# A new order for the steps of one shared schedule in a hybrid attention layer

### Which function is being tuned?

```python
proj = rms_norm(h, attn_norm_gain) @ w_in                 # (2048, 1024) @ (1024, 2304)
qa, ka, va, qb, kb, vb = jnp.split(proj, SPLITS, axis=-1) # 8 query heads and 2 key heads in A, 8 heads in B
qa = apply_partial_rope(rms_norm(qa, q_norm_a), cos, sin) # the same for ka, qb, kb
oa = banded_attention(qa, ka, va, 127, sinks_a)           # in blocks of 128 queries
ob = dilated_attention(qb, kb, vb)                        # (128,1), (512,4), (2048,16), mixed by their sums
h = h + jnp.concatenate([oa, ob], -1) @ w_out
h = h + jnp.square(jax.nn.relu(rms_norm(h, mlp_norm_gain) @ w_up)) @ w_down
```

### What does the change do?

The steps stay the same ones (but for the query gains of GpSimd's norm, now multiplied for two heads of each kind in one instruction, and for that norm's wait on the constants, now behind the product with the inverse root). Their places in the list change: attention items of group A of unit 0 go from gaps 17 to 25 to gaps 20 to 31, that is into unit 1; turns, weight products and splits around them move, in the first steps a read and a root go ahead of turns, and in the tail an empty filler goes ahead of the first scores. In the MLP phase VectorE's split of the first hidden values goes ahead of its split of a weight piece.

```diff
+FIRST_ITEMS = (20, 2 * (Q_TILES + TILES) + 5)
...
     steps += [("scale", 0), ("scale", 1), ("begin", 0), begin, ("begin", 1), ("warm", 30), rest, ("warm", 14), ("chunk", 0, 0)]
-    steps += [("piece", 0), ("piece", 1), ("warm", 4), ("squares", 0), turn_x(1)[0], ("squares", 1), ("x_inv", 0), ("chunk", 0, 1)]
+    steps += [("piece", 0), ("piece", 1), ("warm", 4), ("squares", 0), ("x_inv", 0), turn_x(1)[0], ("squares", 1), ("chunk", 0, 1)]
     steps += [turn_x(1)[1], ("chunk", 1, 0)]
     begin, rest = turn_x(2)
-    steps += [begin, ("read", 0), rest, ("x_inv", 1), ("weigh", 2), ("squares", 2), ("chunk", 1, 1)]
+    steps += [("read", 0), begin, rest, ("x_inv", 1), ("weigh", 2), ("squares", 2), ("chunk", 1, 1)]
     steps += [("squares", 3), ("chunk", 2, 0), ("read", 1)] + turn_x(3) + [("x_inv", 2), ("weigh", 3), ("chunk", 2, 1), ("piece", 2)]
-    steps += [("chunk", 3, 0), ("read", 2)] + turn_x(4) + [("squares", 4), ("constants",), ("weigh", 4), ("chunk", 3, 1), ("read", 3), ("piece", 3), ("x_inv", 3)]
+    steps += [("chunk", 3, 0), ("read", 2)] + turn_x(4) + [("squares", 4), ("weigh", 4), ("chunk", 3, 1), ("read", 3), ("piece", 3), ("x_inv", 3)]
     steps += [("chunk", 4, 0), ("weigh", 5), ("chunk", 4, 1)]
     halves = 2 * CHUNKS_U
     gaps = [[[] for _ in range(halves)] for _ in range(UNITS)]
     for u in range(UNITS):
         g = gaps[u]
-        norms = {5 if u == 0 else 6: ("q", u, 0), 18 if u == 0 else 13: ("k_b", u, 0), 21 + (u + 1 == UNITS): ("k_b", u, 4)}
+        norms = {5 if u == 0 else 6: ("q", u, 0), 15 if u == 0 else 13: ("k_b", u, 0), 21 + (u + 1 == UNITS): ("k_b", u, 4)}
         if u == 0:
-            for at, j in zip((2, 4, 6, 9, 11, 13), range(TURNED, TILES)):
+            for at, j in zip((2, 5, 7, 9, 11, 13), range(TURNED, TILES)):
                 g[at].append(("x_split", j))
                 g[at + 1].append(("squares", j))
             g[0] += [("piece", 4), ("read", CHUNKS_A - 1), ("norm", 0)]
-            g[1] += [("piece", 5), ("norm_root", 0), ("norm", 1)]
+            g[1] += [("piece", 5), ("norm_root", 0), ("norm", 1), ("constants",)]
             g[2].insert(0, ("norm_root", 1))
             for at, b in ((8, 4), (16, 5)):
                 g[at].append(("x_var", b))
                 g[at + 1].append(("x_root", b))
                 g[at + 2].append(("x_end", b))
-            g[13] += [("weigh", 6), ("weigh", 7)]
-            g[9] += turn_group("k_a", 0, 0)
-            g[11] += turn_group("k_a", 0, 3)
-            g[14].insert(0, *turn_group("q", 0, 0, 1))
-            spread(g, 17, 25, attention_beats(items(0, "a")))
+            g[17] += [("weigh", 6), ("weigh", 7)]
+            g[11] += turn_group("k_a", 0, 0)
+            g[13] += turn_group("k_a", 0, 3)
+            g[17].insert(0, *turn_group("q", 0, 0, 1))
+            spread(g + gaps[1], FIRST_ITEMS[0], FIRST_ITEMS[1], attention_beats(items(0, "a")))
         else:
             before = u - 1
             norms[1] = ("k_b", before, 8)
             g[1] += turn_group("k_b", before, 0)
-            g[3] += turn_group("k_b", before, 4)
-            g[0] += [("piece", 4 + 4 * u + b) for b in range(2)]
-            g[12 + (u + 1 == UNITS)] += turn_group("q", u, 0, 1)
+            g[6 if u == 1 else 3] += turn_group("k_b", before, 4)
+            for b in range(2):
+                g[1 + b if u == 1 else 0].append(("piece", 4 + 4 * u + b))
+            g[(14, 12, 13)[u - 1]] += turn_group("q", u, 0, 1)
             beats = attention_beats(items(before, "b") + items(u, "a"))
-            spread(g, 8, halves - 1, beats)
-            g[8] += turn_group("k_b", before, 8)
+            spread(g, 9 if u == 1 else 8, halves - 1, beats)
+            g[9 if u == 1 else 8] += turn_group("k_b", before, 8)
         for at, group in norms.items():
             g[at].insert(0 if u or at < 18 else len(g[at]), ("norm", GROUP_AT[group]))
             if u == 0 and at == 5:
@@ -298,12 +303,14 @@
             else:
                 g[at + 1].insert(0, ("norm_root", GROUP_AT[group]))
         if u + 1 < UNITS:
-            for k, at in enumerate((18, 19, 20)):
+            for k, at in enumerate((18, 20) if u == 0 else (18, 19, 20)):
                 g[at].append(("weigh", 8 + 4 * u + k))
-            gaps[u + 1][4].append(("weigh", 11 + 4 * u))
+            if u == 0:
+                gaps[1][9].append(("weigh", 10))
+            gaps[u + 1][10 if u == 0 else 4].append(("weigh", 11 + 4 * u))
             g[25] += turn_group("q", u, 0)
             for k in range(2):
-                g[((17, 19) if u == 0 else (3, 12))[k]].append(("piece", 6 + 4 * u + k))
+                g[((22, 24), (13, 15), (3, 12))[u][k]].append(("piece", 6 + 4 * u + k))
         else:
             for m in range(OUT_PIECES):
                 g[7 + 2 * m].append(("piece", IN_PIECES + m))
@@ -320,7 +327,7 @@
     early = IN_PIECES + OUT_PIECES
     beats = attention_beats(items(u, "b"))
     tail = [("turn_m", 0, 1), ("norm", GROUP_AT["k_b", u, 8]), ("turn_m", 1, 1), ("norm_root", GROUP_AT["k_b", u, 8])]
-    for filler in (turn_group("k_b", u, 4), [], beats.pop(0), beats.pop(0) + turn_group("k_b", u, 8), []):
+    for filler in (turn_group("k_b", u, 4), [], [], beats.pop(0), beats.pop(0) + turn_group("k_b", u, 8)):
         tail += [out[0].pop(0)] + filler
     tail.append(out[0].pop(0))
     b00, b10, b01, b11 = items(u, "b")
@@ -330,10 +337,10 @@
         tail += beat
         if k == 0:
             tail.append(out[0].pop(0))
+        if k == mixed + 1:
+            tail.append(("turn_m", 0, 2))
         if k in EARLY_BEATS:
             tail.append(("piece", early + EARLY_BEATS.index(k)))
-        if k == mixed + 1:
-            tail.append(("turn_m", 0, 2))
         if k == mixed + 2:
             tail += [out[0].pop(0), ("h", 0)]
         elif k > scored and len(out[1]) > 1:
@@ -836,9 +843,6 @@
                 heads = nt * per
                 first = raw_slot(kind, t0)
                 qk = raw[:, first:first + heads, :]
-                if n == 0:
-                    pool.wait_ge(consts_ready, 1)
-                    pool.wait_ge(rope_done, 1)
 
                 wait(pool, qk_ready, n)
 
@@ -849,14 +853,19 @@
                 link(nc.gpsimd.tensor_scalar(tmp, tmp, -0.5, 1.5, ALU.mult, ALU.add))
                 link(nc.gpsimd.tensor_tensor(inv, tmp, root, ALU.mult))
                 link(nc.gpsimd.tensor_tensor(qk, qk, inv.unsqueeze(2).to_broadcast([P, heads, HD]), ALU.mult))
+                if n == 0:
+                    pool.wait_ge(consts_ready, 1)
+                    pool.wait_ge(rope_done, 1)
 
                 if kind == "q":
-                    runs, dims = [(per * t + 2 * k, 2, k) for t in range(nt) for k in range(2)], HD
+                    for t in range(nt):
+                        heads_of = qk[:, per * t:per * (t + 1), :].rearrange("p (k e) d -> p k e d", e=2)
+                        by = gains[:, 0:2, :].unsqueeze(2).to_broadcast([P, 2, 2, HD])
+                        ins = nc.gpsimd.tensor_tensor(heads_of, heads_of, by, ALU.mult)
                 else:
-                    runs, dims = [(0, heads, 2 if kind == "k_b" else 3)], ROTATED
-                for h0, nh, row in runs:
-                    ins = nc.gpsimd.tensor_tensor(qk[:, h0:h0 + nh, 0:dims], qk[:, h0:h0 + nh, 0:dims],
-                                                  gains[:, row:row + 1, 0:dims].to_broadcast([P, nh, dims]), ALU.mult)
+                    row = 2 if kind == "k_b" else 3
+                    ins = nc.gpsimd.tensor_tensor(qk[:, :, 0:ROTATED], qk[:, :, 0:ROTATED],
+                                                  gains[:, row:row + 1, 0:ROTATED].to_broadcast([P, heads, ROTATED]), ALU.mult)
                 link(ins)
 
                 shape = [P, nt, per, ROPE_HALF]
@@ -1415,8 +1424,8 @@
                 nc.vector.tensor_tensor(lo, turned_ps[:, t], hi.bitcast(F32), ALU.subtract).then_inc(first_lo_done, 1)
 
             for t in range(Q_TILES):
+                first_split(t)
                 split_piece(EARLY_MLP + t)
-                first_split(t)
             for n, (kind, f) in enumerate(order):
                 if n < TOGETHER:
                     continue
```

### What does the profiler show before the change?

How to read it: one execution, slowest core, us unless ns; L and a number is a source line. 1 busy time by engine, 2 the same in 40 slices (tenths; PEclk the granted TensorE clock), 3 DMA queues, 4 the chain that set the end, 5 groups by cost and what they waited for, 6 DMA issues and landing times. The chain is left out here.

```text
span 500.1 us, 9246 instructions; the slowest of 8 cores (496.7 to 500.1 us)
## 1 busy us (share of the span) xinstructions
PE 483.1 (97%) x3513; PEld 455.0 (91%) x3513; DVE 305.6 (61%) x590; ACT 241.0 (48%) x457; POOL 131.0 (26%) x280
## 2 busy tenths in 40 slices
PE   6999798999999999999999999999999999999996
PEld 6989798999999999999999898878899988999885
DVE  5587766787348673488767547283555455554554
ACT  3566743645326543446555343273544455444550
POOL 0487947572534542336303200000000000000000
PEclk9899989999999999999999999999999999999999
DMA  6934921211003010023220321284555555456622
GB/s 143 359 116 164 317 92 64 85 43 43 1 2 103 26 43 1 1 85 128 85 85 1 129 84 42 107 258 165 187 169 185 198 190 186 170 189 197 191 97 84
DMA packets 17756, 60.22 MB, mean 120 GB/s; under 512 B 2224, under 2 KB 2480, under 8 KB 17712
## 3 DMA queue, kind: packets, MB, share of 16 engines
q1 hardware_dynamic: 17712, 59.63, 35.6%
HBM read 58.57 MB, written 1.05 MB: 119 GB/s over the span
## 5 line engine op out<-in xcount | busy, mean ns | idle before, releaser
L1143 PE MATMUL proj_ps<-w_hi,xT_hi 128*128 128x256 f32 x456 | 133.8, 294 | 1.9 <-DVE w_lo L924 1.1
L1145 PE MATMUL proj_ps<-w_hi,xT_lo 128*128 128x256 f32 x456 | 129.6, 284 | 0.0
L1144 PE MATMUL proj_ps<-w_lo,xT_hi 128*128 128x256 f32 x456 | 129.5, 284 | 0.0
L1143 PEld LDWEIGHTS proj_ps<-w_hi,xT_hi 128*128 128x128 f32 x456 | 87.7, 192 | 3.0 <-DVE w_lo L924 1.4
L1144 PEld LDWEIGHTS proj_ps<-w_lo,xT_hi 128*128 128x128 f32 x456 | 87.8, 193 | 0.1
L1145 PEld LDWEIGHTS proj_ps<-w_hi,xT_lo 128*128 128x128 f32 x456 | 87.7, 192 | 0.0
L1393 ACT ACTIVATE relu<-up_ps 128x256 f32<-128x256 f32 x28 | 10.8, 386 | 82.2 <-PE up_ps L1271 82.2
L1428 DVE CAST hidden_hi<-hidden 128x256 fp32r<-128x256 f32 x28 | 8.2, 293 | 66.5 <-ACT hidden L1395 66.5
L748 ACT ACTIVATE own_rows<-proj_ps,x_inv 128x128 f32<-128x128 f32 (+1 forms) x57 | 21.7, 381 | 52.8 <-PE proj_ps L1145 49.2
L1408 DVE TENSOR_TENSOR w_lo<-w_stage,w_hi 128x1024 fp32r<-128x1024 f32 x33 | 39.3, 1223 | 3.2 <-ACT w_hi L1374 3.2
L1102 PE MATMUL t_ps<-ident,probs 128*128 128x128 f32 x216 | 33.3, 277 | 4.0 <-DMA probs<-x_in 2.3
(11 more groups left out here) (222 smaller groups left out, 1151.4 us busy)
## 6 DMA issues: line engine op xcount, KB each, us to landing
w_stage<-w_up_in SPq DMA_DIRECT2D x32, 512.0 KB, 4.3
w_stage<-w_down_in SPq DMA_DIRECT2D x32, 512.0 KB, 3.3
w_stage<-w_in_in SPq DMA_DIRECT2D x16, 512.0 KB, 4.8
w_stage<-w_out_in SPq DMA_DIRECT2D x8, 512.0 KB, 3.3
probs<-x_in SPq DMA_DIRECT2D x6, 512.0 KB, 8.9
mix<-x_in SPq DMA_DIRECT2D x4, 512.0 KB, 10.8
w_stage<-w_in_in SPq DMA_DIRECT2D x4, 256.0 KB, 7.1
v_b<-x_columns_in SPq DMA_DIRECT2D x2, 512.0 KB, 7.1
```

Source lines behind the costliest of these rows:

```text
L1143: nc.tensor.matmul(out, xT_hi[:, t, k, :], hi[:, :, k, :], start=(k == 0), stop=False)
L1144: nc.tensor.matmul(out, xT_hi[:, t, k, :], lo[:, :, k, :], start=False, stop=False)
L1145: ins = nc.tensor.matmul(out, xT_lo[:, t, k, :], hi[:, :, k, :], start=False, stop=(k == KT - 1))
```

### How long did it take before?

| | before |
|---|---|
| median of 3 runs | 502.73 us (501.02 to 516.06) |
| the profiled execution | 501.88 us |
| its span on the slowest core (core 0) | 500.1 us |
| spans of the cores | 496.7 to 500.1 us |
| TensorE (PE) busy | 483.1 us, 97% |
| VectorE (DVE) busy | 305.6 us, 61% |
| ScalarE (ACT) busy | 241.0 us, 48% |
| GpSimd (POOL) busy | 131.0 us, 26% |
| TensorE busy from 60 to 80 us | 15.80 of 20 us, granted clock 0.91 |
| TensorE busy from 80 to 260 us | 180 of 180 us, granted clock 1.00 |

### Did it help?

| | before | after |
|---|---|---|
| median of 5 runs | 502.59 us | 498.73 us |
| lowest run | 501.02 us | 498.44 us |
| the profiled execution | 501.88 us | 500.55 us |
| spans of the cores in it | 496.7 to 500.1 us | 494.2 to 498.8 us |

What follows compares the result with a forecast made beforehand. The prediction took TensorE, busy 97% of the span, to bound the kernel. Gains of 7.7 us less 1.6 us for new waits made 6.1 us, so 496.6 us, with a range of 493.5 to 500.8 us.

Steps and rivals of the forecast that it cites:

- 3.2 + 1.5 us: Turn of unit 0's second query half, gap 14 to 17: 3.2 us wait for GpSimd's norm and 1.5 us slow clock gone.
- the items' place: First attention items over gaps 20 to 31, not 17 to 25: room for exponentials, taking the 1.7 us wait before a turn.
- the allowance of 1.6 us for new waits: Set against the gains: late weight pieces, GpSimd waiting for later loads, unit 0's scores crowding unit 1; 1.6 us in all.
- the late pieces: Pieces 6 and 7 split later; 8 and 9 one and two gaps later, close before their chunk; within the 1.6 us allowed.
- the 1.1 us wait for w_lo at 36 us: TensorE's wait for w_lo in the kernel before, 1.1 us, taken as the size of one new wait.
- The cost named on GpSimd: Loads of pieces 9 and 10 start later, so GpSimd waits for them ahead of a key norm; within the 1.6 us allowed.
- 1.7 us wait before a turn of probabilities: TensorE's wait for an exponential in attention: 1.7 us, to be taken by spreading the first items over gaps 20 to 31.
- 0.7 us wait for the first hidden values: MLP phase: splitting the first hidden values ahead of a weight piece can take this 0.7 us wait.
- 0.6 us for kT_b: Tail: scores moved one out part on can take TensorE's 0.6 us wait for kT_b.
- The merged gain products: GpSimd's norm of the query heads: four products of gains, 2.70 us, become two, so the norm shrinks.
- The slower case: Late pieces and GpSimd's held-up key norm stop TensorE twice for some 4 us each, clock falling behind each: 505 us.

### Why was the prediction right on the direction and too high on the gain?

The forecast was 496.6 us, a gain of 6.1 us; measured were 498.73 us, a gain of 3.9 us by the medians and 3.5 us by the ratio of 0.9931. The range of 493.5 to 500.8 us holds it.

**The main cause of the gain held.** TensorE had stood 3.2 us for GpSimd's norm at the turn of unit 0's second query half, with a slow clock stretch behind. With that turn three half chunks later the wait is gone. With the turn alone put back the kernel took 504.53 us, 1.0064 of the kernel before, while the changed kernel stands at 0.9931: its place gives 6.7 us within the changed kernel, more than the 3.2 + 1.5 us that I had counted. With it put back core 0 waited 3.7 us there, and its granted clock from 60 to 100 us was 0.88 against 0.96, which is worth some 3.2 us of full speed (an estimate, 0.08 of 40 us): the slow clock was the part that I had too small. Without the turn's move the change would have made the kernel slower. The move only pays together with the later attention items: with these alone put back at gaps 17 to 25 the scores stood 3.4 us for the turned queries, and the kernel took 505.50 us, ratio 1.0052. I had priced the items' place at 1.7 us, for another wait; it was worth some 6 us. These differences don't add up to the gain, as each was measured with the other steps in place.

**The size missed by one term: the allowance of 1.6 us for new waits.** It measured some 4.8 us, and this is the main cause of a gain of 3.5 us where 6.1 us were forecast. TensorE waited 2.3 us for weight piece 7 at the start of unit 1 and 1.9 us for piece 9 behind it, and the clock fell again behind one of them in seven of eight cores. With pieces 6 and 7 split in gaps 21 and 22 and pieces 8 and 9 in gap 0 of unit 1, and nothing else changed, the waits for weight pieces in this stretch went from 4.2 to 0 us on core 0 (4.0 to 0 us on the others), the granted clock from 60 to 100 us went from 0.96 to 1.00, and the kernel took 493.00 us, 0.9835 of the kernel before. With only one of the pairs moved it took 496.94 and 497.24 us, which the time can't tell from the changed kernel; the slow clock stayed in three and four of the eight cores, and the slowest core sets the time.

**I named the late pieces, but priced them from the wrong row.** I took the 1.1 us wait for w_lo at 36 us of the kernel before as the size of one such wait. What sets it is what stands ahead of the piece in ScalarE's list: 3.85 us of idle time for a key norm's sums, then the root, an exponential and only then piece 6. The Trainium skill's page "PSUM — Partial Sum Buffer", section "Engine vs sequencer instructions", says that "ScalarE/VectorE/GpSimdE queues are strict FIFO". By that rule a ready piece can't pass a norm that isn't; the trace agrees: GpSimd's three gain products for pieces 6 to 8 took from 68.97 to 75.03 us, so that the first ended near 71 us (an estimate, by a third of that time), and yet piece 6 was rounded only at 76.52 us; with the piece put ahead of the root it was rounded at 68.58 us in that kernel, where the products began at 65.92 us. Pieces 6 and 7 were moved together, so how much of the 2.3 us hangs on each stays open. I had also missed that these waits bring back the slow clock that I had counted as saved.

**The cost named on GpSimd was real and free.** The product of piece 9 waited 7.68 us for a load that hung on the later split of piece 6. No wait of TensorE ended on it. I had put this first among the new costs.

**The small terms.** The 1.7 us wait before a turn of probabilities and the 0.7 us wait for the first hidden values went, as forecast. Of the 0.6 us for kT_b only 0.2 us went. The merged gain products took 2.31 us in two instructions, against 2.70 us in four, and the norm ended at 62.15 us, against 62.49 us: it did not shrink in a way that mattered. Waits of 0.9 us in sum for v_a and v_b, which I hadn't counted, went as well, and w_lo in the first 45 us grew from 1.1 to 1.4 us. These last ones are read from the two traces; their steps weren't tried alone.

**The slower case**, two stops of 4 us each and 505 us, didn't come, though two stops came, at 2.3 and 1.9 us, both for late pieces. Added up from its own terms it would be 502.7 - 7.7 + 8 + 3 = 506 us. What wasn't tried: the same pieces in still other gaps, and whether the slow clock stretch can be avoided while a stop of about 2 us stays.

### What carries over to other kernels?

When steps are moved to take a wait from TensorE, look at every later place where TensorE needs something from the other engines, and at what stands ahead of that work in their in-order lists. Here the two new stops came from the later places of other steps, not from the wait taken away: with the turn put back they were still 4.0 us. Put work that has no open input, as the split of a landed weight piece, ahead of work that waits for another engine, as a norm's root; here two such moves were worth about as much (some 4.8 us) as the whole change had brought (3.5 us). Judge the removal of two stops close together by the pair: with one left the slow clock stretch stayed in some cores, and the slowest core sets the time.

### What did the runs show of the hardware?

- The clock fell after stops as short as 1.7 us, and not every time. In the changed kernel (two stops of 2.3 and 1.9 us, some 10 us apart) seven cores of eight show a mean of 0.96 from 60 to 100 us and one shows 1.00; with only the later stop left (1.7 to 2.1 us) three of eight show 0.96, among them one with 1.7 us and not the one with 2.1 us; with only the 2.3 us stop left four do (two of these also stood 1.3 us for v_b some 20 us earlier); with both gone, and waits of at most 1.0 us in sum, no core does.
- VectorE's small instruction for g_var, 8 elements a row or fewer, took 0.17 or 0.18 us in 16 of its 18 places on core 0, and 1.03 us at the end of GpSimd's weight products (68.97 to 75.03 us) on core 0; in the kernel with pieces 6 to 9 earlier it was 1.03 us too, with the products at 65.92 to 72.02 us. At 161.60 us it took 1.52 us, beside a product from 161.20 to 163.10 us. The product of squares ahead of it took 1.14 us in the one kernel and 0.69 us in the other, beside GpSimd's products in both, so an overlap doesn't always cost. The Trainium skill's page "SBUF — State Buffer", section "Who interferes with whom", says that GpSimd's only read and write ports are the second pair of VectorE, and that whichever comes first holds it. By that rule `tensor_scalar` in its two-port mode waits for GpSimd; these durations agree, and so does core 1 of the changed kernel, where the products ended at 71.90 us and g_var came behind them:

```profile
70.23 2.22 DVE L1018 TENSOR_TENSOR squares<-own_rows 128x512 f32<-128x512 f32 x1
73.20 0.17 DVE L1022 TENSOR_SCALAR g_var<-g_ss 128x8 f32<-128x8 f32 x1
```

There the squares took 2.22 us in its place, and TensorE waited the same 2.3 us for piece 7. In the kernel before, with no product beside them, the two took 0.69 and 0.17 us. So the products made the norm that held piece 6 up some 1.3 to 1.5 us longer (an estimate: 1.14 + 1.03 and 2.22 + 0.17, against 0.69 + 0.17 us); what moving them would give wasn't tried.
